# A hybrid decoder layer on one core: convolved features and half of a threshold search in a stage of their own

## The diff under test

The 14 convolved blocks leave the feature projection, which keeps the 7 others. They get a stage of their own, `stage_conv_features`, between the index and the scan. The norm stage stores both halves of the normed tokens to `hn_halves`; the new stage loads them again in three spans of 688, 688 and 680 tokens, two parts of 344 (340) each. In the first span GpSimd splits a block's weights, and the halves are stored to `w_halves`; in the other spans they are loaded from there. Bits 0 to 15 of the search are counted in this stage, 7 of the 15 rows of blocks on VectorE and 8 on ScalarE; bits 16 to 31 stay in the scan, one in each pass. The transposition of the sampled tokens' convolved features moves from the start of the index to that of the scan, the sums of the feed-forward weights from the feature projection to the scan; GpSimd's masking of `dec` is left out. The diff, cut to its core:

```diff
...
+                def store_halves(i):
+                    sp.wait_ge(c_lo, i.t + 1)
+                    for n, src in enumerate((hi, lo)):
+                        sp.dma_start(A["hn_halves"][n, :, :, bass.ts(i.t, P)], src[:, i.u].bitcast(F32)).then_inc(c_half[i.u], 16)
...
+                store_halves(Turn(0, 0))
...
                     act.wait_ge(c_hT, i.t * 2 + 2)
                     wait(act, c_mm, (i.t - 1) * 3)
+                    wait(act, c_half[i.u], i.k * 32)
                     act.activation(hi[:, i.u], hT[:, i.u], ACT.Copy).then_inc(c_hi, 1)
...
-def stage_feature_projection(nc, A, N, hn_all, hn_lo):
+def stage_key_features(nc, A, N, hn_all, hn_lo):
...
+                for i in blocks:
+                    if i.t + 2 < NA:
+                        load(blocks[i.t + 2])
+                    store(i)
...
+                for i in blocks:
+                    wait(act, c_store[i.u], 16 * i.k)
+                    wait(act, c_half, 32 * i.t)
+                    for c, (at, n) in enumerate(chunks):
+                        act.wait_ge(c_mm, N_CHUNKS * i.t + c + 1)
+                        act.activation(raw[:, i.u, at:at + n], ps[:, c, 0:n], ACT.Copy).then_inc(c_raw, 1)
+                        act.wait_ge(c_raw, N_CHUNKS * i.t + c + 1)
+                        act.activation(half[:, 0, at:at + n], raw[:, i.u, at:at + n], ACT.Copy).then_inc(c_top, 1)
...
+def stage_conv_features(nc, A, masks, sel):
...
+        SPANS = Halves.SPANS
+        H, BUFS, PIECES = SPANS[0][1], 4, 2 * KT
+        hi, lo = (s.sb(n, [P, BUFS, KT, H], F32R) for n in ("hi", "lo"))
+        w, w_lo = s.sb_twin("w", [P, 2, D])
+        w_hi, one = s.sb("w_hi", [P, 2, D], F32R), s.sb("one", [P, 1])
+        raw = s.sb("raw", [P, 2, 3 + 2 * H])
+        acc = s.sb("acc", [P, 2, H])
+        old = s.sb("old", [P, len(SPANS), NC, 3])
+        extra = s.sb("extra", [P, NC, EXTRA])
+        sel.buffers(s, HERE_D)
...
+                def load_w(r):
+                    wait(sp, c_mm, 2 * (r - 1))
+                    if r < NC:
+                        wait(sp, c_keep[r % 2], 32 * (r // 2))
+                        sp.dma_start(w[:, r % 2], A["w_fm"][r]).then_inc(c_w[r % 2], 16)
+                    elif r < ROUNDS:
+                        sp.wait_ge(c_keep[r % 2], 32 * (NC // 2))
+                        for x, part in enumerate((w_hi, w_lo)):
+                            sp.dma_start(part[:, r % 2].bitcast(F32), A["w_halves"][x, r % NC]).then_inc(c_back[r % 2], 16)
+                def keep(r):
+                    if r < NC:
+                        sp.wait_ge(c_low, PARTS * (r + 1))
+                        for x, part in enumerate((w_hi, w_lo)):
+                            sp.dma_start(A["w_halves"][x, r], part[:, r % 2].bitcast(F32)).then_inc(c_keep[r % 2], 16)
+                def load_rows(p, c, pieces):
+                    at, n = SPANS[p][0] + c * SPANS[p][1], SPANS[p][1]
+                    for i in pieces:
+                        x, k = i % 2, i // 2
+                        sp.dma_start((hi, lo)[x][:, slot(p, c), k, 0:n].bitcast(F32),
+                                     A["hn_halves"][x, :, k, at:at + n]).then_inc(c_hn[slot(p, c)], 16)
+                def store(u):
+                    p, j, c, at, n = place(u)
+                    sp.wait_ge(c_act, u + 1)
+                    if p == LAST and c == 1:
+                        end = 3 + 2 * n
+                        sp.dma_start(A["tail"][j], raw[:, j % 2, end - 3 - NB:end]).then_inc(c_tail, 16)
+                    sp.dma_start(A["conv"][j, :, at:at + n], acc[:, u % 2, 0:n]).then_inc(c_store[u % 2], 16)
+                load_w(0)
+                load_rows(0, 0, range(PIECES))
+                load_w(1)
+                sp.dma_start(extra[:], A["extra"]).then_inc(c_extra, 16)
+                sp.dma_start(sel.target[:], A["targets"]).then_inc(c_goal, 16)
+                load_rows(0, 1, range(PIECES))
+                keep(0)
+                for r in range(ROUNDS):
+                    p, j = r // NC, r % NC
+                    keep(r + 1)
+                    if r + 2 < ROUNDS:
+                        load_w(r + 2)
+                    if p < LAST and 1 <= j <= 11:
+                        for i in range(3 * (j - 1), min(3 * j, 2 * PIECES)):
+                            if p == 0 or i >= 0:
+                                load_rows(p + 1, i // PIECES, [i % PIECES])
+                    store(2 * r)
+                    store(2 * r + 1)
+                sp.wait_ge(c_tail, 16 * NC)
+                for u in range(2):
+                    sp.wait_ge(c_store[u], 16 * (UNITS // 2))
+            @block.gpsimd
+            def _(pool):
+                pool.memset(one[:], 1.0).then_inc(c_one, 1)
+                pool.wait_ge(c_one, 1)
+                for r in range(NC):
+                    pool.wait_ge(c_w[r % 2], 16 * (r // 2 + 1))
+                    for h in range(PARTS):
+                        a = w[:, r % 2, h * G:(h + 1) * G]
+                        top = w_hi[:, r % 2, h * G:(h + 1) * G]
+                        pool.tensor_tensor(top, a, one[:].broadcast_to([P, G]), ALU.mult).then_inc(c_top, 1)
+                        pool.wait_ge(c_top, PARTS * r + h + 1)
+                        pool.tensor_tensor(w_lo[:, r % 2, h * G:(h + 1) * G], a, top.bitcast(F32),
+                                           ALU.subtract).then_inc(c_low, 1)
+            @block.scalar
+            def _(act):
+                def copy(u):
+                    p, j, c, at, n = place(u)
+                    r = u // 2
+                    if c == 0:
+                        wait(act, c_conv, 2 * (r - 1))
+                        if p == LAST and j > 1:
+                            act.wait_ge(c_tail, 16 * (j - 1))
+                        act.wait_ge(c_old, 1 + max(0, (r - NC) + 1))
+                        act.activation(raw[:, j % 2, 0:3], old[:, p, j], ACT.Copy)
+                    act.wait_ge(c_mm, u + 1)
+                    if c == 1 and p < LAST:
+                        act.activation(old[:, p + 1, j], ps[:, u % 8, n - 3:n], ACT.Copy).then_inc(c_old, 1)
+                    act.activation(raw[:, j % 2, 3 + c * n:3 + c * n + n], ps[:, u % 8, 0:n], ACT.Copy).then_inc(c_raw, 1)
+                def silu(u):
+                    p, j, c, at, n = place(u)
+                    act.wait_ge(c_conv, u + 1)
+                    act.activation(acc[:, u % 2, 0:n], acc[:, u % 2, 0:n], ACT.Silu, bias=taps(j, 4)).then_inc(c_act, 1)
+                act.wait_ge(c_extra, 16)
+                for u in range(UNITS):
+                    copy(u)
+                    if u:
+                        silu(u - 1)
+                    for i, n in sel.spread(u, UNITS):
+                        sel.count(act, i, n, n + 1)
+                silu(UNITS - 1)
+            @block.vector
+            def _(dve):
+                dve.memset(old[:], 0.0).then_inc(c_old, 1)
+                sel.clear(dve)
+                link = Link(dve, c_dve)
+                def conv(u):
+                    p, j, c, at, n = place(u)
+                    own = min(n, SEQ - at)
+                    a, b = acc[:, u % 2, 0:own], acc[:, u % 2, own:n]
+                    src = lambda k, lo, hi: raw[:, j % 2, c * n + k + lo:c * n + k + hi]
+                    dve.wait_ge(c_raw, u + 1)
+                    wait(dve, c_store[u % 2], 16 * (u // 2))
+                    if own < n:
+                        dve.tensor_scalar(b, src(3, own, n), taps(j, 3), None, ALU.mult)
+                    link(dve.tensor_scalar(a, src(3, 0, own), taps(j, 3), None, ALU.mult))
+                    for k in (2, 1, 0):
+                        if own < n:
+                            dve.scalar_tensor_tensor(b, extra[:, j, 8 + NB * k:8 + NB * (k + 1)], taps(j, k), b, ALU.mult,
+                                                     ALU.add)
+                        ins = dve.scalar_tensor_tensor(a, src(k, 0, own), taps(j, k), a, ALU.mult, ALU.add)
+                        link(ins) if k else ins.then_inc(c_conv, 1)
+                link(dve.memset(sel.dif[:], 0.0))
+                sel.propose(dve, 0, 0)
+                sel.propose(dve, 0, 1)
+                dve.wait_ge(c_extra, 16)
+                dve.wait_ge(c_goal, 16)
+                for u in range(UNITS):
+                    conv(u)
+                    for what, i, n in sel.steps_at(u, UNITS):
+                        if what == "count":
+                            sel.count_here(dve, n)
+                        else:
+                            sel.take(dve, i, n)
+                            sel.propose(dve, i + 1, n)
+            @block.tensor
+            def _(pe):
+                for u in range(UNITS):
+                    p, j, c, at, n = place(u)
+                    r = u // 2
+                    if j == 0:
+                        pe.wait_ge(c_hn[slot(p, c)], filled(p, c))
+                    wait(pe, c_raw, u - 7)
+                    out, last = ps[:, u % 8, 0:n], 3 * KT - 1
```

(137 more changed lines are left out.)

191 lines of the change are left out of this document (71 added, 120 removed).

## What the kernel has to compute

```python
hn = rms_norm(x, P['g_pre_mix'][l])
(aq, ak, av, aqi, aki, awi, dqkv, dbeta, dalpha, dgate, sz, sxbc, sdt) = split_cols(hn @ P['w_in'][l], IN_SIZES)
o_a = attn_fn(...)                 # indexer_topk, then attention over the chosen keys
dqkv, dn_buf = causal_conv(dqkv, dn_buf, P['dn_conv_w'][l]);  q, k, v = silu(dqkv)
o_b, dn_s = gated_delta_rule(...)  # the scan
sxbc, ssm_buf = causal_conv(sxbc, ssm_buf, P['ssm_conv_w'][l])
sxbc = jax.nn.silu(sxbc + P['ssm_conv_b'][l])
y, ssm_h = ssd_scan(...)           # the scan

def indexer_topk(qi, wi, ki_all, pos, n_sel):
    dots = jnp.einsum('bthd,bsd->bths', qi, ki_all) * IDX_DIM ** -0.5
    score = jnp.einsum('bth,bths->bts', wi * IDX_HEADS ** -0.5, jax.nn.relu(dots))
    vals, idx = lax.top_k(jnp.where(visible[None], score, -jnp.inf), n_sel)
    return idx, jnp.isfinite(vals)
```

## Where the time went without the edit

| | us | share of the span |
|---|---|---|
| median of 3 runs | 3940.72 | |
| profiled execution, own time | 3944.15 | |
| its span | 3942.4 | 100% |
| TensorE busy (PE) | 3645.8 | 92% |
| VectorE busy (DVE) | 2547.0 | 65% |
| ScalarE busy (ACT) | 1874.0 | 48% |
| GpSimd busy (POOL) | 473.6 | 12% |

### One profiled run, no edit

How to read it: one execution, slowest core, us unless ns; L and a number is a source line. 1 busy time by engine, 2 the same in 40 slices (tenths; PEclk the granted TensorE clock), 3 DMA queues, 4 the chain that set the end, 5 groups by cost and what they waited for, 6 DMA issues and landing times. The chain is left out here.

```text
span 3942.4 us, 56398 instructions
## 1 busy us (share of the span) xinstructions
PE 3645.8 (92%) x20599; PEld 3139.4 (80%) x20599; DVE 2547.0 (65%) x4136; ACT 1874.0 (48%) x3072; POOL 473.6 (12%) x392
## 2 busy tenths in 40 slices
PE   8999999696999999869989999799999999989999
PEld 8999999543888888859855555599999999978877
DVE  3235441496678778679727754488787788846566
ACT  5531222486899999656522233243343344322233
POOL 0012221001344344200002300000000000000000
PEclk9999999765799889779989999899999999999999
DMA  3255666601011111051044332157767555448565
GB/s 121 97 194 149 180 196 216 152 16 40 24 45 37 52 36 37 22 149 41 23 139 140 121 111 86 53 176 220 216 191 212 180 187 178 161 156 319 198 257 189
DMA packets 296064, 524.13 MB, mean 133 GB/s; under 512 B 54724, under 2 KB 179068, under 8 KB 286460
## 3 DMA queue, kind: packets, MB, share of 16 engines
q1 hardware_dynamic: 283116, 440.14, 33.9%
q0 software_dynamic: 8064, 69.21, 7.3%
q10 hardware_dynamic: 4640, 11.61, 0.7%
HBM read 408.39 MB, written 182.37 MB: 150 GB/s over the span
## 5 line engine op out<-in xcount | busy, mean ns | idle before, releaser
L157 PE MATMUL all_p_bank<-fu_v_hi,fu_w_hi 128*128 128x344 f32 (+1 forms) x1848 | 594.4, 322 | 28.9 <-DVE fu_w_lo L3249 20.6
L157 PE MATMUL all_p_bank<-fu_v_hi,fu_w_lo 128*128 128x344 f32 (+1 forms) x1848 | 593.4, 321 | 0.0
L157 PE MATMUL all_p_bank<-fu_v_lo,fu_w_hi 128*128 128x344 f32 (+1 forms) x1848 | 592.4, 321 | 0.0
L1847 ACT ACTIVATE sn_junk<-sc_score,sl_nfb 128x768 bf16<-128x768 f32 (+11 forms) x384 | 551.8, 1441 | 4.1 <-DVE sl_nfb L1817 4.1
L157 PEld LDWEIGHTS all_p_bank<-fu_v_hi,fu_w_hi 128*128 128x128 f32 x1848 | 349.3, 189 | 35.9 <-DVE fu_w_lo L3249 25.7
L157 PEld LDWEIGHTS all_p_bank<-fu_v_lo,fu_w_hi 128*128 128x128 f32 x1848 | 349.6, 189 | 0.0
L157 PEld LDWEIGHTS all_p_bank<-fu_v_hi,fu_w_lo 128*128 128x128 f32 x1848 | 349.6, 189 | 0.0
L157 PE MATMUL fp_p_o<-fp_hn_hi,h_w_hi 128*128 128x412 f32 (+1 forms) x840 | 295.5, 352 | 14.2 <-DVE h_hn_lo L459 9.1
L157 PE MATMUL fp_p_o<-fp_hn_hi,h_w_lo 128*128 128x412 f32 (+1 forms) x840 | 294.6, 351 | 0.0
L157 PE MATMUL fp_p_o<-h_hn_lo,h_w_hi 128*128 128x412 f32 (+1 forms) x840 | 294.1, 350 | 0.0
L2728 PE MATMUL mc_p_mix<-wt_w_out,mc_mix 128*128 128x512 f32 x544 | 257.6, 615 | 20.6 <-DMA wt_w_out<-in_w_out 10.8
(11 more groups left out here) (537 smaller groups left out, 8145.1 us busy)
## 6 DMA issues: line engine op xcount, KB each, us to landing
fu_w<-scratch_w_sum SPq DMA_DIRECT2D x264, 256.0 KB, 4.1
fu_w<-in_w_quarter SPq DMA_DIRECT2D x198, 256.0 KB, 3.9
scratch_w_sum<-in_w_quarter POOLq DMA_DIRECT2D x6, 5632.0 KB, 36.5
fd_ring<-scratch_act SPq DMA_DIRECT2D x48, 704.0 KB, 5.4
scratch_down_sum<-in_down_quarter POOLq DMA_DIRECT2D x24, 704.0 KB
all_hn<-scratch_act SPq DMA_DIRECT2D x24, 704.0 KB, 5.8
scratch_conv<-fp_acc SPq DMA_DIRECT2D x14, 1028.0 KB, 5.9
scratch_halves<-fp_acc_lo SPq DMA_DIRECT2D x14, 1024.0 KB, 7.8
```

The source lines that it names most:

```text
L157: last = pe.matmul(out, a, b, start=k == 0, stop=k == n - 1)
L1847: act.activation(self.junk[0:p, j % 2, 0:w], src, ACT.Sign, bias=self.nfb[0:p, n:n + 1].bitcast(F32), accum_out=self.cnt[0:p, n:n + 1]).th ...
```

## Timing with the edit

The kernel now needs 3.9% more time.

The changed kernel takes 4095.77 us, the median of 4 runs (4084.86 to 4105.47), against 3942.64 us for the kernel before, run beside it: 153 us more, ratio 1.0388, 95% interval 1.0359 to 1.0416. The profiled execution has a span of 4083.1 us, 140.7 us over that of before. The next table splits this difference; each column is one profiled execution, which for the changed kernel is the fastest of its four (11 us under the median), for the third column the slowest of ten (37 us over) and for the last the fastest of five (28 us under). A stage begins with the first instruction that SyncE issues for it; the norm stage is counted up to the first matmul of the features.

The account below looks back on a forecast made before the run. TensorE was taken to limit the feature stage, with TensorE and ScalarE nearly full in the scan. 100 us added, 60 given back by the scan, 8 for transposing, 4 from the index: net 44 slower, 3985 us, range 3905 to 4050.

Parts of the forecast that it names:

- the new feature stage 100 us dearer: Convolved features: 75 us for engines and transfers in lockstep, 20 for first halves' load, 5 for another start and end.
- the scan 60 us shorter for its smaller search: Scan: one search bit a pass saves VectorE 4 us a pass; with a somewhat higher clock 17 passes give back 60 us.
- 8 us for a transposition: Scan's start: transposing the sampled rows there adds 8 us.
- the index 4 us shorter: Index stage: it gives back 4 us.
- The forecast's way to the faster side: Transfers hide, scan near full clock gives 110 us, kernel ends at 3900 us; faster by over 0.2% had chance 0.25.
- three engines and the transfers in lockstep: New feature stage: TensorE, VectorE, ScalarE and larger weight transfers hold each other up, costing 75 us.
- the forecast's 3.5 for each: New feature stage: an estimated 3.5 us of VectorE, and as much of ScalarE, for each unit of 24 matmuls.
- where 20 were forecast: New feature stage's start: loading the first 3 MB of halves, in SBUF before, takes 20 us.

Follow-up runs that it names:

- the third column: The changed kernel with the six sums of feed-forward weights issued in the key feature and index stages instead of the scan: 3949.63 us, ratio 1.0034.
- the last: The changed kernel with the sums kept in the scan, each transfer cut in two halves, one in each of 16 passes: 3983.70 us, ratio 1.0113.

## Afterwards

### Why the prediction was wrong

The forecast was 44 us slower, 3985 us in a range of 3905 to 4050: the new feature stage 100 us dearer, the scan 60 us shorter for its smaller search, 8 us for a transposition, the index 4 us shorter. Measured were 153 us more, 4095.8. The direction was right and the size was not.

The main cause of the loss is the sums of the feed-forward weights, which the change moved from the feature stage into the scan. With the six sum steps issued in the stages before the scan, and nothing else changed back, the kernel took 3949.6 us, 0.34% over the kernel before instead of 3.88%: of the loss, 3.5 points or some 140 us go with the sums' place. Each step puts one or two transfers of 5.6 MB beside a 384 KB load that the scan needs soon; that load landed after up to 48.8 us instead of at most 7.2, GpSimd, VectorE and TensorE stood one behind the other, and TensorE went on at a lower clock. Of the fifteen intervals between the scan's chunks, the six with a sum step lasted 44.5 to 81 us, eight of the others 36 in the mean. That makes 127 us. For some 70 of them TensorE stood without work, and most of the rest are the same matmuls at clocks of 0.60 to 0.81 instead of 0.95 to 1.00. How much of the lower clock the waits brought about is not shown.

- **The failed step: that the scan gives back 60 us.** The forecast counted what the search leaves and put the moved sums at nothing, without a reason, though the change moves them into the scan. The scan rose by 30 us. The gain itself was there and larger than said: with the same sums in sixteen half-size transfers the scan took 633.6 us against 728.7, 95 us less, in the fastest of five executions; with the sums moved out it took 651.4, 77 us less, in the slowest of ten. In the first of the two it came from shorter waits and from the clock, 0.96 instead of 0.88 over most of the stage. The forecast's way to the faster side put the scan's gain at 110 us, above both. Its 3900 us are not added up from its terms, and lie below the stated range.
- **New feature stage 100 us dearer: right in size.** It takes 410.3 us for work that took 322.0 in the feature stage, 88 more. The reason given, three engines and the transfers in lockstep everywhere, was half wrong. The second and third spans run at 4.0 us for a unit of 24 matmuls, near TensorE's 3.8; VectorE and ScalarE need 3.5 and 3.3 us for one in the second span, as the forecast's 3.5 for each had it. It is the first span that takes 163 us instead of 113; with the split of the weights left out it took 133, so 30 of its 50 extra us are the split, which waits for each load to land. The other 20 stay open. From the stage's first instruction to its first matmul it takes 11.8 us (653.4 to 665.2), where 20 were forecast.
- **The norm stage was left out of the sum.** Storing the tokens' halves there in pieces of 512 bytes lengthened it by 24.5 us; a run that stored them from the next stage, in pieces of 8 KB, started the features at 243.8 us instead of 267.8 and left their length at 159 us. Whether the place or the size of the pieces did it is open.
- **Transposition 8 us, index 4 us shorter:** the 14 transposing matmuls hold TensorE for 3 us, and from the scan's first load to its first chunk it is 39.5 us, 44.2 before; no run prices the transposition alone. Features and index together fell by 322.0 us; the index alone kept its length within 1 us.

Without the long transfers in the scan the terms nearly cancel: 88 and 24.5 us lost, 77 to 95 won. With the sums moved out of the scan the kernel was still 0.34% slower, so the direction would have held; the norm stage put at nothing and a scan gain put too low work against each other.

### What to carry to other kernels

When a diff moves background transfers, price them in the stage where they land: find the loads that this stage needs next, and ask how long each can be late before an engine stands. Here landings of up to 12 us cost little, and one of 38 us stopped three engines. Cut such transfers to less than the slack, or issue them in a stage that can spare the time, and look at the longest landing, not at the mean bandwidth. The landing is not all: with the sums in small packets the longest was 18.9 us, and the kernel still took 4081.1 us: GpSimd stood 31.7 us before it could issue a second adding transfer, and the scan's intervals passed at a clock of 0.81.

### What the runs showed of the hardware that was not expected

**A load waits by the size of the other queue's packets.** While both were under way, a sum's packets held 40 KB and the load's 0.9 KB, and the load took 38.1 us; with packets of 4 KB for the sum it took 4.2 us beside the same bytes. The Trainium skill, "DMA: Bandwidth & Descriptors", section "Queues, rings and completion order", says that an engine takes turns between its queues one whole packet at a time. The two landings agree with it.

**An interval can lose more by the clock than by waiting.** In one interval of the changed kernel with a single sum of 5.6 MB, and in the next, the engine windows are:

```profile
1421.00:1465.50 44.50, 42.35 (x280) 38.79 (x279) 29.26 (x70) 23.30 (x39) 16.81 (x17) 0.81 0.35 108
1465.50:1502.40 36.90, 35.97 (x280) 32.45 (x280) 28.82 (x70) 23.30 (x39) 17.67 (x18) 0.95 0.34 70
```

TensorE idles 2.2 us of the first 44.5, but its clock is 0.81, and the interval is 7.6 us longer than the next at 0.95. The clock has two levels, 1.2 and 2.4 GHz, so 0.81 is a mix of the two. That the idle time brought the clock down is not shown. In the run with the sums out of the scan TensorE was busy in all of the 10 us in which the clock fell, and stayed at the lower level for 30 us more while it was busy all the time; no run here shows what brought it back. (Busy counts an instruction up to a modelled end and does not say how much of the engine works.) The Trainium skill's "TensorE: Matmul & The Clock Gate", Part 1, says that the default is throttled and activity releases it; those 30 us, busy in the profile, do not agree with this sentence as it stands.
